# Reordering four places of a two-block transformer kernel: the differential attention's first step and last head, the mixed sum's transposes, the final norm

**Profile.** The page is one execution under the profiler, slowest core; times in us unless marked ns, Lnnn a source line. Parts: engine busy times, 40 slices in busy tenths (PEclk is TensorE's granted clock), DMA queues, the critical chain, the costliest instruction groups (busy, mean ns, idle before and its releaser), DMA issues.

```text
span 2407.2 us, 29396 instructions
## 1 busy us (share of the span) xinstructions
PE 2374.2 (99%) x11532; PEld 1960.9 (81%) x11532; DVE 1381.6 (57%) x2079; ACT 963.0 (40%) x1719; POOL 72.7 (3%) x146
## 2 busy tenths in 40 slices
PE   8999999999999999999999999999999999999998
PEld 8778888888888888888888888888877888888887
DVE  4667876766768787675544223223356535574655
ACT  4434443425545444344444223332245534433332
POOL 3000000000000000000100001100000000000000
PEclk9999999999999999999999999999999999999999
DMA  4124324333113332332222332222321122323231
GB/s 142 55 72 129 129 75 139 106 105 105 54 53 106 105 115 78 107 104 74 84 70 70 107 103 70 87 70 100 97 71 53 53 88 82 111 70 122 88 122 70
DMA packets 177061, 219.19 MB, mean 91 GB/s; under 512 B 9987, under 2 KB 131040, under 8 KB 176816
## 3 DMA queue, kind: packets, MB, share of 16 engines
q1 hardware_dynamic: 173152, 204.82, 26.4%
q0 software_dynamic: 3792, 12.75, 1.7%
HBM read 215.43 MB, written 5.27 MB: 92 GB/s over the span
## 4 chain that ended last, share of the span: by engine, by line
PE 94%; DVE 3%; ACT 1%; issue 1%; DMA 0%; SPq 0%; DVEq 0%; ACTq 0%
PE B L585 44%; PE A L585 41%; PE C L585 7%; PE C L1040 1%; DVE ar L2291 0%; PE C L1311 0%; DVE WL L2084 0%; DMA X<-in_x 0%; DVE XL L2238 0%; PE C L1149 0%; PE C L650 0%; PE C L869 0%; DVE st L2393 0%; PE A L650 0%; DVE Y L2412 0%
## 5 line engine op out<-in xcount | busy, mean ns | idle before, releaser
L2084 DVE TENSOR_TENSOR WL<-RAW,WH 128x1024 fp32r<-128x1024 f32 (+3 forms) x346 | 395.6, 1185 | 388.6 <-ACT WH L1426 388.4
L585 PE MATMUL B<-XH,WH 128*128 128x512 f32 (+1 forms) x1432 | 542.8, 383 | 1.2 <-ACT XH L1482 0.8
L585 PE MATMUL B<-XH,WL 128*128 128x512 f32 (+1 forms) x1432 | 534.9, 377 | 0.0
L585 PE MATMUL B<-XL,WH 128*128 128x512 f32 (+1 forms) x1432 | 520.3, 379 | 2.5 <-DVE XL L2238 2.3
L1426 ACT ACTIVATE WH<-RAW 128x1024 fp32r<-128x1024 f32 (+4 forms) x362 | 353.0, 1026 | 404.1 <-PE A L585 263.6
L585 PEld LDWEIGHTS B<-XH,WH 128*128 128x128 f32 x1432 | 269.2, 188 | 68.7 <-issue 14.1
L585 PEld LDWEIGHTS B<-XH,WL 128*128 128x128 f32 x1432 | 269.2, 188 | 50.5
L585 PEld LDWEIGHTS B<-XL,WH 128*128 128x128 f32 x1432 | 260.3, 189 | 51.9 <-DVE XL L2238 4.1
L585 PE MATMUL A<-WH,XH 128*128 128x512 f32 (+2 forms) x688 | 260.7, 379 | 1.0 <-issue 1.0
L585 PE MATMUL A<-WH,XL 128*128 128x512 f32 (+2 forms) x688 | 259.2, 377 | 0.0
L585 PE MATMUL A<-WL,XH 128*128 128x512 f32 (+2 forms) x688 | 259.1, 377 | 0.0
(11 more groups left out here) (370 smaller groups left out, 2989.9 us busy)
## 6 DMA issues: line engine op xcount, KB each, us to landing
RAW<-in_w_in SPq DMA_DIRECT2D x33, 1024.0 KB, 5.1
RAW<-in_mlp_w_up SPq DMA_DIRECT2D x32, 1024.0 KB, 5.4
RAW<-in_mlp_w_down SPq DMA_DIRECT2D x26, 1024.0 KB, 5.3
RAW<-in_w_in SPq DMA_DIRECT2D x48, 512.0 KB, 4.4
RAW<-in_w_ffn_in SPq DMA_DIRECT2D x22, 1024.0 KB, 5.1
RAW<-in_w_ffn_out SPq DMA_DIRECT2D x8, 1024.0 KB, 5.0
ar<-in_mlp_w_down SPq DMA_DIRECT2D x6, 1024.0 KB, 7.7
RAW<-in_mla_w_o SPq DMA_DIRECT2D x4, 1024.0 KB, 4.9
```

The costliest lines, as they stand in the source:

```text
L585: return nc.tensor.matmul(dst, l, r, start=first, stop=last)
L2084: x = tt(WL[s][:, part], RAW[s][:, part], f32(WH[s][:, part]), ALU.subtract)
```

**Old kernel.**

| what | value |
|---|---|
| time, median of 3 runs (lowest, highest) | 2409.36 us (2408.81, 2410.16) |
| the profiled execution: its time, its span | 2408.98 us, 2407.2 us |
| TensorE busy, share of the span | 2374.2 us, 99% |
| VectorE / ScalarE busy | 1381.6 us, 57% / 963.0 us, 40% |
| granted clock of TensorE, mean | 0.998 of full speed |
| differential attention, step 0: last exponential ends | 1758.35 us |
| differential attention, step 1: last score matmul ends | 1760.83 us |
| last matmul of the program ends | 2399.04 us |
| last instruction of VectorE ends | 2404.75 us |

**Reference program.**

```python
def diff_attention(q, k, v, lam):
    ...
    for blk in range(S // Q_BLOCK):
        ...
        s = jnp.einsum('bqhcd,bkhcd->bhcqk', qb, kb)
        ...
        s = jnp.where(allowed, s + bias[None, :, None], -jnp.inf)
        p = jax.nn.softmax(s, axis=-1)
        a = p[:, :, 0] - lam * p[:, :, 1]
        outs.append(jnp.einsum('bhqk,bkhe->bqhe', a, vb))
    return jnp.concatenate(outs, axis=1)

def second_block(x, norm_gains, ...):
    ...
        hd = (rmsnorm(hd, diff_subln[l]) * (1.0 - lam_init)).reshape(B, S, DIFF_W)
        ...
        gm, gd, gr = jnp.split(jax.nn.sigmoid(gates), 3, axis=-1)
        y = (gm * (hm.astype(x.dtype) @ w_mlstm_out[l])
             + gd * (hd.astype(x.dtype) @ w_diff_out[l])
             + gr * (hr.astype(x.dtype) @ w_ret_out[l]))
        y = y @ w_out[l]
        x = x + rmsnorm(y, g[1])

        h2 = rmsnorm(x, g[2])
        a, u = jnp.split(h2 @ w_ffn_in[l], 2, axis=-1)
        f = (jax.nn.silu(a) * u) @ w_ffn_out[l]
        x = x + rmsnorm(f, g[3])
    return x
```

**Modification.**

1. In the differential attention VectorE writes step 0's weighted map before it takes step 1's maxima.
2. In the second chunk of the attention's output product TensorE runs feature blocks 4, 5 and 6 of all four tokens first and block 7, the last head, after them; the wait for the last head stands between.
3. The eight transposed blocks of the mixed sum are made in two halves, both in banks `B` and `C`: the first between the last two chunks of `mix2`, the second between tokens 1 and 2 of the first chunk of `wout`. The high and low halves on ScalarE and VectorE move accordingly.
4. At the end ScalarE takes one root of a constant before the last squares, so that the table is loaded there; VectorE scales the first half of all four tokens (`first_half`) behind the first column half, not two of them behind the second one.

```diff
-    ("yt", 0, 1, 2, 2, 0, 0),
+    ("yt", 0, 0, 4, 4, 0, 0),
...
         _, ra, rb, n0, _, _ = BASE[name]
+        if name == "yt":
+            four = eight_banks(ra, rb, n0)[4:]
+            return [(bank, free, n + turn) for turn in range(2) for bank, free, n in four]
         return eight_banks(ra, rb, n0)
...
-        def tokens(c, s, xh, xl, k0, nk, n, rnd, first=True, last=True, ready=None):
+        def tokens(c, s, xh, xl, k0, nk, n, rnd, first=True, last=True, ready=None, between=None):
...
             for t in range(T):
+                if between and t == 2:
+                    between()
...
         tokens(c0, slot(c0), YH, YL, 0, 4, 512, ra, True, False)
         diff_by_feature(HEADS - 1)
-        c_all_free(pe, n0)
-        tokens(c0 + 1, slot(c0 + 1), YH, YL, 4, 4, 512, ra, False, True)
+        pe.wait_ge(lo_ready, c0 + 2)
+        wh, wl = grid(WH[slot(c0 + 1)], 4, 512), grid(WL[slot(c0 + 1)], 4, 512)
+        for ks in ((4, 5, 6), (7,)):
+            if 7 in ks:
+                c_all_free(pe, n0)
+            for t in range(T):
+                for k in ks:
+                    r = mm3(A[t][:], YH[:, k, tok(t)], YL[:, k, tok(t)], wh[:, k - 4, :], wl[:, k - 4, :], False, k == KD - 1)
+                if 7 in ks:
+                    r.then_inc(chunk_done if t == T - 1 else tok_done, 1)
         for kh in range(2):
             tokens(c0 + 2 + kh, slot(c0 + 2 + kh), XH, XL, 4 * kh, 4, 512, ra + 1, kh == 0, kh == 1)
-        for kh in range(2):
-            tokens(c0 + 4 + kh, slot(c0 + 4 + kh), YH, YL, 4 * kh, 4, 512, ra + 2, kh == 0, kh == 1)
-
-        pe.wait_ge(s_("mixed"), 16)
-        transposed("yt", Y)
-        tokens_half(BASE["wout"][0], 0, BASE["wout"][1], XH, XL, ready_of("yt"))
+        def mixed_turns(half):
+
+            pe.wait_ge(s_("mixed"), 12 + 4 * half)
+            for k in range(4 * half, 4 * half + 4):
+                bank, free, n = banks_of("yt")[k]
+                pe.wait_ge(free, n)
+                for t in range(T):
+                    r = nc.tensor.transpose(bank[:, tok(t)], Y[:, t, tok(k)], ident[:])
+                r.then_inc(turned, 1)
+
+        tokens(c0 + 4, slot(c0 + 4), YH, YL, 0, 4, 512, ra + 2, True, False)
+        mixed_turns(0)
+        tokens(c0 + 5, slot(c0 + 5), YH, YL, 4, 4, 512, ra + 2, False, True)
+
+        c0, r0, ready = BASE["wout"][0], BASE["wout"][1], ready_of("yt")
+        tokens(c0, slot(c0), XH, XL, 0, 4, 512, r0, True, False, ready, lambda: mixed_turns(1))
+        tokens(c0 + 1, slot(c0 + 1), XH, XL, 4, 4, 512, r0, False, True, ready)
...
         split(c0 + 5)
         split(c0 + 6)
-
-        hi_transposed("yt", XH)
+        hi_transposed("yt", XH, range(4))
...
         split(c0 + 1)
+        hi_transposed("yt", XH, range(4, 8))
         split(c0 + 2)
...
+        nc.scalar.activation(stat(NMR), stat(EPSILON), ACT.Sqrt)
         for h in range(2):
             for t in range(T):
                 act.wait_ge(a_free[t], ra + 1 + h)
...
         diff_max(0)
+        diff_weights(0)
         diff_max(1)
-        diff_weights(0)
...
         for c in range(c0 + 3, c0 + 7):
             split(c)
+        lo_transposed("yt", XH, XL, range(4))
         mix2_half(1, g0 + 2, c0 + 5, lambda t: dve.wait_ge(a_free[t], ra + 2))
 
-        lo_transposed("yt", XH, XL)
         c0, ra, _, _, g0, _ = BASE["wout"]
         split(c0 + 1)
+        lo_transposed("yt", XH, XL, range(4, 8))
         split(c0 + 2)
...
                         split(c + 3)
-                        first_half(0)
-                        first_half(1)
+                        for u in range(T):
+                            first_half(u)
                     elif n == 2 and h:
-                        if t < 2:
-                            first_half(t + 2)
                         add_normed(t)
```

More of the change, by code:

```diff
@@ L1466, in seven, with hi_transposed @@
             split(d + 7)
-        def hi_transposed(name, dst):
-            for k, (bank, _, _) in enumerate(banks_of(name)):
+        def hi_transposed(name, dst, ks=range(8)):
+            for k in ks:
+                bank, _, _ = banks_of(name)[k]
                 act.wait_ge(turned, turn(name, k + 1))
@@ L2223, in common_sums, with lo_transposed @@
                         z.then_inc(common_done, 1)
-        def lo_transposed(name, hi, lo):
-            for k, (bank, free, _) in enumerate(banks_of(name)):
+        def lo_transposed(name, hi, lo, ks=range(8)):
+            for k in ks:
+                bank, free, _ = banks_of(name)[k]
                 dve.wait_ge(turned_hi, turn(name, k + 1))
```

**Estimate beforehand.** TensorE, busy for 99% of the span, was taken to set the time, so only its waits and the tail could be saved. Savings of 1.75 + 1.55 + 1.5 + 1.5 = 6.3 us gave 2403.1 us, range 2401.8 to 2405.0.

**Outcome.** Change in run time: -0.33%.

The changed kernel takes 2400.96 us (median of 8 runs, 2400.70 to 2401.66), the kernel before beside it 2408.86 us (8 runs, 2408.34 to 2410.16): 7.9 us less, ratio 0.9967, 95% interval 0.9958 to 0.9976. The profiled execution took 2400.70 us, its span is 2398.9 us against 2407.2 us before.

The account below looks back on a forecast made before the run.

Parts of the forecast that it names:

- sum of 6.3 us: Whole change: savings at three TensorE waits and the end, 1.75 + 1.55 + 1.5 + 1.5 us, giving 2403.1 us.
- The first step's wait goes, 1.75 us: Differential attention, first step: weighted map ready before the second scores end, so TensorE's 1.8 us wait shrinks by 1.75 us.
- The last head's wait goes, 1.55 us: Last head: 36 matmuls of three other feature blocks cover TensorE's 1.6 us wait for the low half, saving 1.55 us.
- The transposes' wait goes, 1.5 us: Before the output product: transposes in two halves remove TensorE's 1.5 us wait for the mixed sum, saving 1.5 us.
- The end gives 1.5 us: Last norm: table load and two scalings move into idle time, tokens cost 3.40 us each, fourth starts 1.5 us earlier.
- The strongest way to the other side, accumulators handed back late, 2406.2 us: Around the last mixing: VectorE late, both middle savings of 1.5 us return as waits; chance within 0.2%: 0.14.

Follow-up runs that it names:

- the later ones: The changed kernel run again with no edit, beside the kernel before: 2400.32 us (5 runs) against 2409.91 us, 9.6 us less.

**Why the forecast had the right way and too small a size.**

The main cause of the 7.9 us: TensorE, which was busy for 99% of the span, no longer waits at three places, and VectorE ends the last norm earlier. Between landmarks in the two traces the three waits are worth 5.4 us and the end 1.5 us, 6.9 us together. On top of that the kernel spends less time at half clock: each of the five traces of a kernel with the first step's wait has a stretch of 3.4 us at half clock, at 1076 us or right behind this wait, and neither of the two of the changed kernel has one ahead of its last matmul. With the first step's wait alone put back into the changed kernel the median rose by 3.9 us, from 2400.32 to 2404.19 us, while the wait itself is 1.8 us; in that trace the granted clock is 0.50 behind the wait, and the matmuls there take 1.6 us longer.

The step of the forecast that failed is its sum of 6.3 us. It sized the three waits by their rows at 4.8 us, and they measured 5.4 us; and it put the clock behind a wait at nothing. Of the measured 7.9 us 1.0 us lies beyond the 6.9 us of the four places; how much of this is that clock stays open. The measured time came out 0.8 us below the lower end of the range. All four places did what the forecast said of them; the lost overlap and the clock were not in it.

- *The first step's wait goes, 1.75 us.* Right for the wait, within 0.1 us: from the last scores' matmuls to the transpose 2.48 us passed before (1760.13 to 1762.61) and 0.63 us after (1758.76 to 1759.39). The weighted map is ready ahead of the second scores, as was said. What was missing is the clock behind the wait. Where the granted clock fell behind it, matmuls of 512 columns that start 0.23 us apart started 0.43 us apart. In two of five traces of kernels that have this wait the clock was at half behind it; in the other three it had been at half at 1076 us instead, and in none at both. The Trainium skill, page "TensorE: Matmul & The Clock Gate", part 1, says that the clock gate sets the array's clock by how busy it has been of late; the traces agree, with half clock right behind this wait in two of them and 2.4 GHz ahead of it.
- *The last head's wait goes, 1.55 us.* Too small: from the transposes' start to the next matmul's start it was 2.16 us and is 0.36 us, 1.8 us saved. The wait row, 1.56 us, counts from the modelled end of the last instruction to the start of the next one. Instructions that don't wait start before the one ahead has ended (here matmuls that the trace shows as 0.39 us long start 0.23 us apart), and that overlap is lost as well.
- *The transposes' wait goes, 1.5 us.* Too small for the same reason: with the transposes alone changed, the stretch from the last head to the feed-forward network shrank from 113.8 to 112.1 us, 1.7 us.
- *The end gives 1.5 us.* Right, on both counts: the first token's add to the fourth's took 11.8 us and takes 10.3 us, and with the end alone changed it was 10.3 us too. The margin was thinner than the forecast had it. It named over 3 us of idle time on VectorE ahead of the first token, against the delay of the squares alone; of these 0.18 us are left. VectorE now waits 1.35 us for the squares, which the table load of 1.28 us holds up, and the two further scalings take 1.6 us more. That the first token was not late was partly luck. The load's 1.28 us are what the Trainium skill gives, page "ScalarE: Activation LUTs", "What ACT_TABLE_LOAD costs": 1283 ns; the trace agrees.
- *The strongest way to the other side, accumulators handed back late, 2406.2 us.* It didn't happen: no wait of TensorE stands in the changed stretch that was not there before.

TensorE around the last head's transposes, kernel before, then kernel after:

```profile
1938.70 0.60 PE L1331 MATMUL C<-ident,xtmp 128*128 128x128 f32 x4
1940.86 0.50 PE L585 MATMUL A<-WH,YH 128*128 128x512 f32 x1 [1.56 <-DVE YL L2784]
```

```profile
1935.44 0.60 PE L1336 MATMUL C<-ident,xtmp 128*128 128x128 f32 x4
1935.80 0.48 PE L588 MATMUL A<-WH,YH 128*128 128x512 f32 x1
```

Counted between the same matmuls, by their order of start, all eleven traces agree on the parts. From the 8300th to the 8600th, around the first step, it is 63.0 to 63.1 us without the wait, 64.9 us with it, and 66.4 to 66.5 us with it and half clock behind it. From the 9401st to the 10001st it is 127.6 us with both later waits, 125.8 to 126.0 us with one of them and 124.1 us with neither. From the 5000th to the 5600th, around 1076 us, it is 126.4 us without half clock and 127.5 to 127.8 us with it.

How the excess over the 6.9 us, 1.0 us beside the first runs and 2.7 us beside the later ones, divides is open. That the first step's wait costs more than itself is shown, by its return and by its removal alone (3.9 and 3.5 us for a wait of 1.8 us). For the other two waits no trace has half clock behind them; put back one at a time they cost 1.3 to 3.0 us and 2.1 to 3.8 us, too wide to tell. A stretch of half clock between 1073 and 1080 us stood in 6 of the 11 traces and in neither of the two of the changed kernel; the work there is the same in all, and what decides it was not found. This stretch too stands behind a wait of TensorE that the change leaves in place, 1.7 us for VectorE's low half at the norm edge in all eleven traces; in the kernel before it ends at 1073.72 us and the clock falls 1.9 us later. The traces also differ by up to 2.7 us in when they come to that place (1058.06 to 1060.75 us), and neither of these extremes has a stretch of half clock in its clock rows until then. Of these 2.7 us 1.9 us are there by the 21st matmul (10.40 and 12.32 us), 1.0 us of them a longer wait of TensorE for the first loads of the input (6.5 and 7.5 us). So part of the scatter has nothing to do with the change.

**What to carry to other kernels.**

A wait of the engine that sets the pace costs more than its row: read the gap between the starts on both sides of it, here 1.8 us where the row had 1.6 us, and look at the granted clock of the microseconds behind it, which cost another 1.6 us in one trace. The mean granted clock of an execution is no substitute where the ends of two kernels differ, since it counts the time behind the last matmul too. When a change of a few microseconds is judged, one pair of traces can differ by a stretch at half clock that lies ahead of the change; take the lead at a landmark just ahead of it first and subtract it. Moving work into idle time needs the sum of all that moves there and of what it waits for: of 3.2 us on VectorE 0.18 us were left.

**What the runs showed of the hardware that was not expected.**

The kernel before varied by 4.5 us over 33 executions, the changed one by 1.2 us or less in each comparison, of 8 and 5 executions. All nine stretches of half clock ahead of the last matmul, in eleven traces, lasted 3.4 us; in the six at 1076 us one cost 1.1 to 1.4 us. A wait of TensorE of 1.8 us, with 2.5 us between the starts on either side, was followed by 3.4 us at half clock in two of five traces. The wait of 1.7 us at the norm edge was followed by one in six of eleven. No half clock was seen behind the waits of 1.6 and 1.5 us, each of which six traces have.
